# Decode value sums behind the second and fourth slab of an iteration, with the low half between two state steps

### Which function is being tuned?

```python
def dilated_attn_decode(q, k_all, v_all, buf_len, dil, n_back):
    ...
    s = jnp.einsum('bshe,bsjhe->bhsj', q, kg, preferred_element_type=jnp.float32) * ATT_SCALE
    p, lse = masked_softmax_lse(s, valid[None, None])
    o = jnp.einsum('bhsj,bsjhe->bshe', p, vg.astype(jnp.float32))
    return o, lse.transpose(0, 2, 1)
...
    merged = (jax.nn.sigmoid(gate_a) * (att @ p['w_attn_branch'])
              + jax.nn.sigmoid(gate_s) * (s_out @ p['w_ssm_branch']))
    x = x + merged @ p['w_out']
```

### Which lines change?

The value sums of an iteration's two samples go from behind the third and sixth slab (third and seventh in the first iteration) to behind the second and fourth (third and fourth in the first iteration). VectorE's reads of them, the loads of the cached values and the waits move along. The transpose goes from behind the seventh to behind the sixth slab of the last iteration, and the low half from the end of that iteration to between two steps of the state.

```diff
 # SyncE, gates_b
-                    if j in ((1, 5) if opening else (0, 4)):
-                        values_in(i, j // 4)
+                    if j in (1, 3):
+                        values_in(i, j // 2)
 # ScalarE, gates_b
-                    if last and j == 6:
+                    if last and j == 5:
                         act.wait_ge(pv_read, NS + 2)
                         act.activation(halves(att_hi[:])[:, :, :, H1], by_parity(att_v[:, :, NT:T]), ACT.Copy).then_inc(att_hi_ready, 1)
 # VectorE, state_turn_back
                 dve.tensor_tensor(d_tmp[:, 1], z_out[:, 1], E[:, 0], ALU.mult).then_inc(zi_step, 1)
+                if last:
+                    dve.wait_ge(att_hi_ready, 3)
+                    dve.tensor_tensor(halves(att_lo[:])[:, :, :, H1], by_parity(att_v[:, :, NT:T]),
+                                      halves(att_hi[:].bitcast(f32))[:, :, :, H1], ALU.subtract).then_inc(att_lo_ready, 1)
                 dve.wait_ge(zi_step, 5 * k + 5)
 # VectorE, gates_b
                     if at_end and j == 5:
-                        add_values(NS - 1)
+                        values_out()
                     if j in ((2, 6) if opening else (1, 5)):
-                        state_turn_back(2 * i + j // 4, j // 4)
-                    if j in ((2, 6) if opening else (2, 5)) and not (at_end and j == 5):
-                        add_values(2 * i + j // 4)
-                    if at_end and j == 6:
-                        values_out()
-                    if at_end and j == 7:
-                        dve.wait_ge(att_hi_ready, 3)
-                        dve.tensor_tensor(halves(att_lo[:])[:, :, :, H1], by_parity(att_v[:, :, NT:T]),
-                                          halves(att_hi[:].bitcast(f32))[:, :, :, H1], ALU.subtract).then_inc(att_lo_ready, 1)
+                        state_turn_back(2 * i + j // 4, j // 4, at_end and j == 5)
+                    if j == (2 if opening else 1):
+                        add_values(2 * i)
 ...
                         times_rstd(gates[:, bass.ds(KD + 4 * i + 2 * g, 2), :], ph, i, g, j).then_inc(evacuated, 1)
+                        if g == 0:
+                            add_values(2 * i + 1)
 # TensorE, y_products
-                pe.wait_ge(pv_read, k + 2 if k < NS - 1 else NS + 2)
+                pe.wait_ge(pv_read, k + 3 if k % 2 == 0 else k + 2 if k < NS - 1 else NS + 2)
 # TensorE, value_sums
-                if k:
-                    pe.wait_ge(y_read, k)
+                if k > 1:
+                    pe.wait_ge(y_read, k - k % 2)
                 pe.wait_ge(pv_read, k + 1)
 # TensorE, turn_values
                 pe.wait_ge(pv_read, NS + 1)
+                pe.wait_ge(y_read, SC - 1)
 # TensorE, gates_b
-                    if j in ((2, 6) if i == 0 else (2, 5)):
-                        value_sums(2 * i + j // 4)
-                    if i == ph.iters - 1 and j == 6:
+                    if j == (2 if i == 0 else 1):
+                        value_sums(2 * i)
+                    if j == 3:
+                        value_sums(2 * i + 1)
+                    if i == ph.iters - 1 and j == 5:
                         turn_values()
```

More of the change, by code:

```diff
@@ L1362, in state_turn_in, with state_turn_back @@
                 dve.tensor_tensor_scan(z_out[:, 0], M, z_in[:, 0], 0.0, ALU.mult, ALU.add).then_inc(scan_ready, 1)
-            def state_turn_back(k, h):
+            def state_turn_back(k, h, last):
                 E = tab[h][:, E0:M0].rearrange("p (a c) -> p a c", a=2)
```

### What did one profiled run look like?

How to read it: one execution, slowest core, us unless ns; L and a number is a source line. 1 busy time by engine, 2 the same in 40 slices (tenths; PEclk the granted TensorE clock), 3 DMA queues, 4 the chain that set the end, 5 groups by cost and what they waited for, 6 DMA issues and landing times.

```text
span 2079.6 us, 48839 instructions
## 1 busy us (share of the span) xinstructions
PE 2066.8 (99%) x19331; PEld 2050.3 (99%) x19331; DVE 1343.4 (65%) x1449; ACT 986.7 (47%) x1189; POOL 449.4 (22%) x510
## 2 busy tenths in 40 slices
PE   9999999999999999999999999999999999999999
PEld 9999999999999999999999999999999999999999
DVE  7567567775555767766768968665555555555555
ACT  6654344444444545654454365554443444434443
POOL 0686414420000206763304430110000000000000
PEclk9999999999999999999999999999999999999999
DMA  8987789997897788759959976679887888878974
GB/s 252 275 276 226 260 260 270 279 264 260 251 266 221 234 299 277 236 179 321 329 177 326 283 229 196 193 248 279 263 260 244 254 271 265 260 244 256 268 217 159
DMA packets 442478, 526.47 MB, mean 253 GB/s; under 512 B 41520, under 2 KB 423392, under 8 KB 439552
## 3 DMA queue, kind: packets, MB, share of 16 engines
q1 hardware_dynamic: 427184, 507.59, 78.7%
q0 software_dynamic: 3248, 11.62, 1.6%
q10 hardware_dynamic: 11936, 5.72, 1.4%
HBM read 506.75 MB, written 105.04 MB: 294 GB/s over the span
## 4 chain that ended last, share of the span: by engine, by line
PE 92%; DVE 3%; DMA 3%; POOL 1%; ACT 1%; issue 1%; SPq 0%; ACTq 0%; DVEq 0%; POOLq 0%
PE pa L1551 30%; PE pa L1556 29%; PE pa L1552 29%; DMA qb<-q_dram 2%; DVE w_lo L1063 1%; PE pb L1754 0%; DMA raw<-in_w_in 0%; DVE xg_lo L1080 0%; DMA raw<-in_ffn_w_up 0%; PE pb L1862 0%; PE pb L1892 0%; POOL silu_v L2175 0%; DMA out_kv_p<-k_rows 0%; ACT w_hi L665 0%; PE pa L1920 0%
## 5 line engine op out<-in xcount | busy, mean ns | idle before, releaser
L1063 DVE TENSOR_TENSOR w_lo<-raw,w_hi 128x1024 fp32r<-128x1024 f32 x735 | 930.5, 1279 | 510.5 <-ACT w_hi L665 505.7
L665 ACT ACTIVATE w_hi<-raw 128x1024 fp32r<-128x1024 f32 x735 | 767.1, 1054 | 664.1 <-PE pa L1556 552.1
L1551 PE MATMUL pa<-xg_hi,w_hi 128*128 128x264 f32 x3960 | 924.6, 278 | 0.0
L1552 PE MATMUL pa<-xg_lo,w_hi 128*128 128x264 f32 x3960 | 916.2, 276 | 0.0
L1551 PEld LDWEIGHTS pa<-xg_hi,w_hi 128*128 128x128 f32 x3960 | 748.4, 189 | 8.3 <-issue 6.3
L1552 PEld LDWEIGHTS pa<-xg_lo,w_hi 128*128 128x128 f32 x3960 | 748.6, 189 | 0.2
L1556 PE MATMUL pa<-xg_hi,w_lo 128*128 128x264 f32 x3960 | 526.5, 276 | 0.0
L1556 PEld LDWEIGHTS pa<-xg_hi,w_lo 128*128 128x128 f32 x3960 | 483.3, 189 | 0.0
L1551 PE MATMUL pa<-act_hi,w_hi 128*128 128x264 f32 x1632 | 378.4, 276 | 0.0
L1552 PE MATMUL pa<-act_lo,w_hi 128*128 128x264 f32 x1632 | 377.9, 276 | 0.0
L1552 PEld LDWEIGHTS pa<-act_lo,w_hi 128*128 128x128 f32 x1632 | 308.5, 189 | 0.0
(11 more groups left out here) (364 smaller groups left out, 1353.3 us busy)
## 6 DMA issues: line engine op xcount, KB each, us to landing
raw<-in_ffn_w_up SPq DMA_DIRECT2D x172, 512.0 KB, 6.3
raw<-in_ffn_w_gate SPq DMA_DIRECT2D x171, 512.0 KB, 5.1
out_kv_s<-in_cache_kv_w SPq DMA_DIRECT2D x165, 512.0 KB
raw<-in_ffn_w_down SPq DMA_DIRECT2D x160, 512.0 KB, 4.6
raw<-in_w_in SPq DMA_DIRECT2D x152, 512.0 KB, 5.6
raw<-in_w_out SPq DMA_DIRECT2D x32, 512.0 KB, 4.9
raw<-in_w_ssm_branch SPq DMA_DIRECT2D x16, 512.0 KB, 4.6
raw<-in_ffn_w_down SPq DMA_DIRECT2D x16, 384.0 KB, 4.0
```

The source lines that it names most:

```text
L665: act.activation(w_hi[:, slot], raw[:, slot], ACT.Copy).then_inc(hi_ready, 1)
L1063: dve.tensor_tensor(w_lo[:, slot], raw[:, slot], w_hi[:, slot].bitcast(f32), ALU.subtract).then_inc(lo_ready, 1)
L1551: pe.matmul(out, wh, in_order(hi), start=first, stop=False)
L1552: pe.matmul(out, wh, in_order(lo), start=False, stop=False)
```

### How long did it take before?

| What | Before |
| --- | --- |
| Median of 3 runs | 2078.71 us (2077.58 to 2079.99) |
| Profiled execution, its own time | 2081.41 us |
| Span of that execution | 2079.6 us |
| TensorE matmul busy (share of the span) | 2066.8 us (99%) |
| VectorE busy | 1343.4 us (65%) |
| ScalarE busy | 986.7 us (47%) |
| GpSimd busy | 449.4 us (22%) |
| Chain that ended last, TensorE's share | 92% |

### What did the forecast say?

TensorE was taken to bound this stretch, with slabs back to back. 4.9 us gained, about 4.3 lost and a possible slow restart of up to 1.7 us came out near nothing: 2078.8 us, range 2075 to 2082.

### Faster or slower?

The kernel needs nearly the same time, 0.18% more.

The changed kernel takes 2081.44 us (median of 20 runs, 2077.64 to 2087.43) against 2077.86 us before (20 runs, 2074.62 to 2081.08). The ratio is 1.0018, with a 95% interval of 1.0012 to 1.0023: slower by 2.5 to 4.8 us. The spread has grown as well, from 6.5 to 9.8 us. The profiled execution of the changed kernel took 2078.35 us and is among its quickest, and that of the kernel before (2081.41 us) is among its slowest, so the two traces show where time moved but not the whole difference.

What follows compares the result with a forecast made beforehand.

Steps and rivals of the forecast that it cites:

- small waits of the later iterations: Later iterations, slab four: sums wait for a read behind the state's last step, together an estimated 1.2 us.
- The new wait: Opening iteration, after slab four: TensorE waits about 2.6 us for VectorE's copy of the first sums, never given back.
- slow restart behind the new wait: Opening iteration: some chance that TensorE also restarts slowly after its new wait, up to 1.7 us.
- gain at the end: Last gate slab to first branch slab: about 7.6 us against 2.7 undisturbed, so about 4.9 us gained.
- The small waits: Output products after the opening iteration, about 0.5 us, and later iterations' waits for the sums' read, 1.2 us.
- The next output products: Iteration after the opening one: first output products meet a state that is not ready, about 0.5 us.

### Why was the prediction right on the range and called a loss nothing?

The measured 2081.4 us lies within the forecast range of 2075 to 2082 and within 0.2% of before, as was thought likeliest. But the forecast put gain and loss at nearly the same size, 4.9 against 4.3 us, and the change is slower by 3.6 us. That the range held is in part luck. The gain was put 1.85 us too high and the small waits of the later iterations 1.0 us too high, and these two errors pull in opposite ways; the ratio of 1.0018 stands close to the 0.2% that was to divide "within" from "slower", and its interval reaches across.

**Main cause.** In the first iteration the second value sums now come right behind the fourth slab, and they need a 0.28 us read of the first sums that VectorE has behind the last step of the state. TensorE stands 2.6 to 3.2 us for it in the two traces, and in most executions its clock falls shortly after. With the first iteration's old order put back alone, the kernel took 2075.1 us, 3.0 below the kernel before; with the new order in the first iteration alone, it took 2083.5 us, 5.4 above. The two add up to 2.4, against 3.6 measured for the whole, within their intervals. The medians also part the waits from the clock: with the wait filled by transposes that nobody reads, the changed kernel took 2079.4 us with every execution at clock 1.000. That is 4.25 more than with the old order, also at 1.000 throughout, and is the price of the waits; the 2.3 from there to the changed kernel (1.3 against 3.6 above the kernel before) are the clock's, known to about 2 us either way.

**The new wait was right, in place and cause.** The forecast said 2.6 us, from the slab's end at 1101.8 us and the read's at 1104.3 us in the trace before. One trace shows 2.6, another 3.2, the one with the wait filled 3.1 from the slab's end to the sums, and one of the kernel with only the first iteration changed 3.6. With that read put ahead of the state's steps, the wait fell to 0.8 us and the time by 3.0. What was not seen: the change also has the loads of values out of the way earlier, so four weight slabs are issued back to back (4.63 us of issuing in the changed kernel's trace) where there were two, then values, then two. The first of them was rounded 6.5 us after its issue began in both traces with the old loads, and 7.0 to 8.0 us after it in all six with the new ones (7.0 and 7.6 in the changed kernel's two). Behind it stand VectorE's split and the state, so the wait now varies with a transfer. The kernel with the old order of sums keeps the new loads, was at 7.6 us and had no such wait, so the late slab costs only where TensorE needs the read at once. That the order of the loads makes it late was not tried by itself.

**The clock was mis-sized.** The forecast named a slow restart behind the new wait as a chance only, of up to 1.7 us. It is the ordinary case: 18 of 20 executions of the changed kernel, and 6 of 11 in a second set, have a mean granted clock of 0.999 or 0.998, and with the wait filled all 11 have 1.000. Of those 31 executions the seven at 1.000 have a median of 2079.2 us and the other 24 one of 2081.6. Where a trace caught a fall, 1.7 us of work were lost each time: behind the first iteration's wait in the kernel with that iteration alone changed, and behind the phase's last wait in that kernel and in the kernel before. Neither of the two traces of the changed kernel caught it, so its place there rests on the filled wait and on the kernel with the first iteration alone changed.

The Trainium skill, in "TensorE: Matmul & The Clock Gate", Part 1, "What's actually happening", says that "the default state is throttled, and activity releases the throttle". The trace that caught the fall in the first iteration agrees: 0.50 from 1102 us, within a microsecond of the end of TensorE's wait of 3.6 us, and 1.00 again at 1106 us, after it had worked on from 1101 us. The changed kernel's two traces, with waits of 2.6 and 3.2 us, stayed at 1.00.

**The gain at the end was mis-sized.** The forecast had 4.9 us: the 3.2 us wait for the low half, and the slow work behind it. The traces show 3.05 from the fourth slab of the last iteration to the state's transposes two phases on. The wait did fall to 0.2 us, and the low clock is gone. TensorE's timeline has the low products of the last gate slab and of the first branch slab, before and then after:

```profile
1194.74 1.06 PE L1556 MATMUL pa<-xg_hi,w_lo 128*128 128x264 f32 x8
...
1201.46 1.97 PE L1556 MATMUL pa<-att_hi,w_lo 128*128 128x264 f32 x8
```

```profile
1194.76 1.06 PE L1556 MATMUL pa<-xg_hi,w_lo 128*128 128x264 f32 x8
...
1197.98 1.06 PE L1556 MATMUL pa<-att_hi,w_lo 128*128 128x264 f32 x8
```

From the end of the one to the end of the other it is 7.6 us before and 3.2 after, so 4.4 of the 4.9 us did come. Most of the other 1.4 went just behind: TensorE now comes to the branch's third group before its PSUM bank is free. The chain after, from the last gates to that group:

```profile
1198.62 0.63 DVE gates L1108
...
1199.82 0.63 ACT gates L923
1200.45 0.96 ACT w_hi L665
...
1202.57 0.71 DVE gates L1479
1203.33 0.38 PE pa L1551
```

VectorE scales the last gates at 1198.6 us, about as early as before (1198.9). ScalarE's sigmoids and its next slab stand behind them, then the gate product on VectorE, and TensorE waits 0.7 us at 1203.3, with 0.4 more at the next phase's start. The forecast took the whole stretch as TensorE's, and did not ask what comes next on VectorE and ScalarE once TensorE arrives 3 us sooner.

**The small waits were put too high in sum, 1.7 us against 1.0.** The next output products wait 0.8 us where 0.5 were forecast; it is GpSimd's half of the state that comes last. For the later iterations 0.2 us are left between the two landmarks, instead of the 1.2 estimated, and TensorE waited 0.3 us in all where the first iteration had its old order and no wait ahead of them.

So the sum reads: 3.6 us lost by the first iteration's order and 3.05 gained at the end in the traces, and a clock that used to fall at the end (29 of 32 executions of the kernel before are below 1.000, and none of 11 with that wait filled by transposes), and now falls in the first iteration in most executions, for about 2 us. The 3.05 holds the return of the old fall, so what is added to the 0.6 us of the traces is the new fall alone. That gives 2.6 of the 3.6 us measured, inside its interval of 2.5 to 4.8. The trace behind this sum is one of the changed kernel's quickest executions and has the shortest wait, 2.6 us; with the 3.1 to 3.6 of the other three traces that have this order, an estimated 0.5 to 1.0 us more is accounted for. Which wait the untraced executions had is not known.

### What carries over to other kernels?

When work on the bound engine moves earlier, look at what it waits for in the other engines' program order: here a 0.28 us read behind 3 us of unrelated steps cost about 3 us, and it is the first iteration, which has another order, that has to be worked through by itself. The gaps of about 3 us on TensorE cost their length here and in most executions some 1.7 us more by the clock, and work that nobody reads is a quick way to tell the two apart. A gain behind a wait should be followed to the next engine that sets the pace; here most of 1.4 of 4.4 us went there. A single profiled execution can be the mildest one: the traced wait of the changed kernel was the shortest of four.

### What did the runs show that was not expected?

The mean clock of single executions, seen only to a thousandth, was a sharper sign than the times: filling the last wait of the kernel before turned 3 of 32 executions at 1.000 into 11 of 11, while the time's interval still included no difference. Within the kernel before, though, executions at 0.998 are not longer than those at 0.999 (medians 2078.16 and 2078.26 us), so it tells where to look and is no measure of the loss.

The same wait of about 3 us let the clock fall in one execution and not in another: 0.50 behind 3.6 us (first iteration alone changed) and 0.57 over 1200 to 1204 us behind 3.2 us (kernel before), but 1.00 behind 2.6 and 3.2 us in the changed kernel's two traces. What makes the difference was not found.
